# A hybrid decoder layer on one core: the order of the score products of each attention head, and where the copy of the head before is waited for

**Profile.** The page is one execution under the profiler, slowest core; times in us unless marked ns, Lnnn a source line. Parts: engine busy times, 40 slices in busy tenths (PEclk is TensorE's granted clock), DMA queues, the critical chain, the costliest instruction groups (busy, mean ns, idle before and its releaser), DMA issues.

```text
span 1773.8 us, 22623 instructions
## 1 busy us (share of the span) xinstructions
PE 1696.8 (96%) x7846; PEld 1367.2 (77%) x7846; DVE 1320.6 (74%) x1022; ACT 1073.8 (61%) x965; POOL 204.2 (12%) x190
## 2 busy tenths in 40 slices
PE   6999999999999699999999999999999999999995
PEld 5767766667888578888888888888888888888884
DVE  5772533435344579989998999899899989998993
ACT  6543224433232357777777776877677777777772
POOL 3300000000000101111112111211121111111110
PEclk9999998999999589999999999999999999999997
DMA  7323121012232669999999999999999999999993
GB/s 258 109 71 119 48 71 48 24 48 89 101 138 79 228 258 334 381 386 359 389 383 372 370 379 392 359 384 386 383 369 375 388 379 370 383 381 380 369 382 106
DMA packets 104872, 480.35 MB, mean 271 GB/s; under 512 B 10320, under 2 KB 10912, under 8 KB 72032
## 3 DMA queue, kind: packets, MB, share of 16 engines
q1 hardware_dynamic: 94864, 450.46, 66.6%
q0 software_dynamic: 8704, 24.75, 6.2%
q10 hardware_dynamic: 1264, 4.59, 0.7%
HBM read 466.58 MB, written 19.86 MB: 274 GB/s over the span
## 4 chain that ended last, share of the span: by engine, by line
PE 90%; DVE 4%; ACT 3%; issue 1%; DMA 0%; POOL 0%; POOLq 0%; ACTq 0%; DVEq 0%
PE ps L719 40%; PE ps L1231 20%; PE ps L740 20%; PE ps L1290 1%; PE ps L689 1%; PE ps L696 1%; PE ps L1302 1%; PE ps L1313 1%; PE ps L648 1%; PE ps L707 1%; PE ps L702 1%; PE ps L1242 1%; DVE wl L1369 1%; DMA xg<-hf_scratch,now 0%; PE ps L1261 0%
## 5 line engine op out<-in xcount | busy, mean ns | idle before, releaser
L802 DVE TENSOR_TENSOR el<-ring,eh 128x2048 fp32r<-128x2048 f32 x384 | 860.2, 2283 | 100.6 <-ACT eh L547 100.6
L547 ACT ACTIVATE eh<-ring 128x2048 fp32r<-128x2048 f32 x384 | 728.4, 1916 | 158.4 <-PE ps L719 109.1
L719 PE MATMUL ps<-eh,xh 128*128 128x512 f32 x1024 | 279.5, 395 | 3.0 <-DVE xl L862 3.0
L719 PE MATMUL ps<-el,xh 128*128 128x512 f32 x1024 | 275.4, 391 | 0.0
L719 PE MATMUL ps<-eh,xl 128*128 128x512 f32 x1024 | 274.5, 390 | 0.0
L719 PEld LDWEIGHTS ps<-eh,xh 128*128 128x128 f32 x1024 | 190.7, 189 | 48.8 <-DVE el L802 5.7
L719 PEld LDWEIGHTS ps<-el,xh 128*128 128x128 f32 x1024 | 193.4, 189 | 40.5
L719 PEld LDWEIGHTS ps<-eh,xl 128*128 128x128 f32 x1024 | 193.0, 189 | 40.3
L740 PE MATMUL ps<-eh,ah 128*128 128x512 f32 x512 | 161.9, 398 | 0.0
L1369 DVE TENSOR_TENSOR wl<-ring,wh 128x2048 fp32r<-128x2048 f32 x40 | 92.9, 2323 | 92.0 <-ACT wh L1080 92.0
L1231 PE MATMUL ps<-hh,wh 128*128 128x512 f32 x384 | 159.3, 415 | 0.0
(11 more groups left out here) (261 smaller groups left out, 1826.0 us busy)
## 6 DMA issues: line engine op xcount, KB each, us to landing
ring<-in_w_gate_up_dram SPq DMA_DIRECT2D x256, 1024.0 KB, 9.0
ring<-in_w_down_dram SPq DMA_DIRECT2D x128, 1024.0 KB, 8.6
ring<-in_w_in_dram SPq DMA_DIRECT2D x26, 1024.0 KB, 5.1
ring<-in_w_mem_kv_dram SPq DMA_DIRECT2D x4, 1024.0 KB, 6.9
ring<-in_w_o_dram SPq DMA_DIRECT2D x4, 1024.0 KB, 4.9
xm<-in_x_dram SPq DMA_DIRECT2D x4, 512.0 KB, 10.5
ring<-in_w_br_sb_dram SPq DMA_DIRECT2D x2, 1024.0 KB, 5.0
ring<-in_w_br_conv_dram SPq DMA_DIRECT2D x2, 1024.0 KB, 5.1
```

What stands on the lines that cost most here:

```text
L547: act.activation(eh[:, n % BUFS, :], ring[:, slot_of(e, n), :], ACT.Copy).then_inc(w_hi, 1)
L719: mm = pe.matmul(ps[:, n, :], x_[:, k, :], w_[:, k % BUFS, 512 * n:512 * n + 512], start=False, stop=(k == GU - 1 and z_ == 2))
L802: dve.tensor_tensor(el[:, n % BUFS, :], ring[:, slot_of(e, n), :], eh[:, n % BUFS, :].bitcast(F32), ALU.subtract).then_inc(w_lo, 1)
```

**Old kernel.**

| what | value |
|---|---|
| time, median of 3 runs | 1774.63 us (1772.31 to 1775.68) |
| profiled execution, its own time | 1775.94 us |
| its span | 1773.8 us |
| mean granted TensorE clock | 0.974 |
| PE busy | 1696.8 us (96%) |
| DVE busy | 1320.6 us (74%) |
| ACT busy | 1073.8 us (61%) |
| POOL busy | 204.2 us (12%) |
| chain of waits, PE's share | 90% |

**Computes.**

```python
SEQ = 512; SB_HEADS = 8; SB_HEAD_DIM = 64; MEM_TOKENS = 256; MEM_HEADS = 4; MEM_HEAD_DIM = 128

# stick-breaking attention, each head; causal is strict (key < query)
z = einsum('bhqd,bhkd->bhqk', q, k) * scale
log_stay = where(causal, log_sigmoid(-z), 0.0)
log_between = cumsum(log_stay, axis=3, reverse=True) - log_stay
w = where(causal, exp(log_sigmoid(z) + log_between), 0.0)
o = einsum('bhqk,bhkd->bhqd', w, v)

# memory attention, each head
sc = einsum('bshd,bmhd->bhsm', q, k) * (MEM_HEAD_DIM ** -0.5)
p = softmax(sc, axis=-1)
o = einsum('bhsm,bmhd->bshd', p, v)
```

**Change tried.** Scores are issued with the tile of bank 4 last. In `mscore` the order of the query tiles becomes 2, 3, 0, 1 (bank 5, then bank 4), and the wait for the copy of the head before stands ahead of tile 0 instead of ahead of all. In `z` the key tiles go 3, 2, 1, 0, and the wait for the copy stands ahead of tile 0. In its place at the start come waits for what the other banks still need: that ACT has read them (`mexp_done`, `w_done`), or for the first stick-breaking head the copy of the last but one memory head. `z_done` now counts twice for each head, after tile 2 and after tile 0, and ACT starts on tiles 2 and 3 after the first count. The products themselves, their number and their shapes are the same.

```diff
@@ ACT, soft
                     h, = x
-                    act.wait_ge(z_done, h + 1)
                     if h:
                         act.wait_ge(sp_done, 2 * h)
-                    for b, (lo, hi) in (((2, 3), (OFF[2], PACKED)), ((0, 1), (0, OFF[2]))):
+                    for n, (b, (lo, hi)) in enumerate((((2, 3), (OFF[2], PACKED)), ((0, 1), (0, OFF[2])))):
+                        act.wait_ge(z_done, 2 * h + n + 1)
                         for i in b:
                             e_ = act.activation(we[:, OFF[i]:OFF[i] + WIDTH[i]], ps[:, 4 + i, P * i:SEQ], ACT.Abs)
@@ PE, mscore
                     else:
-                        pe.wait_ge(om_saved, h)
-                    for t in range(NT):
+                        pe.wait_ge(mexp_done, h)
+                    for t in (2, 3, 0, 1):
+                        if h and t == 0:
+                            pe.wait_ge(om_saved, h)
                         mm = pe.matmul(ps[:, 4 + t // 2, (t % 2) * MEM:(t % 2 + 1) * MEM], qm[:, h, t * P:(t + 1) * P],
@@ PE, z
-                    if h == 0:
-                        pe.wait_ge(om_saved, MH)
-                    else:
-                        pe.wait_ge(o_saved, h)
-                    for i in range(NT):
+                    for i in reversed(range(NT)):
+                        if i == NT - 1:
+                            if h == 0:
+                                pe.wait_ge(om_saved, MH - 1)
+                            else:
+                                pe.wait_ge(w_done, NT * h)
+                        if i == 0:
+                            if h == 0:
+                                pe.wait_ge(om_saved, MH)
+                            else:
+                                pe.wait_ge(o_saved, h)
                         pe.matmul(ps[:, 4 + i, P * i:SEQ], kT[lo:lo + DH, h // 2, P * i:P * (i + 1)],
                                   qT[lo:lo + DH, h // 2, P * i:SEQ], start=True, stop=True)
                         mm = pe.matmul(ps[:, 4 + i, P * i:P * (i + 1)], identb[:, :], maskb[:, :], start=False, stop=True,
                                        skip_group_check=True)
-                    mm.then_inc(z_done, 1)
+                        if i % 2 == 0:
+                            mm.then_inc(z_done, 1)
```

**Forecast.** PE was taken to bound the kernel where the change acts; eleven waits for copies, 2.4 + 0.8 + 5.5 = 8.7 us, perhaps 9 in all, gave 1774.6 - 9 = 1765.6 us, range 1760 to 1771 us.

**Outcome.** Faster: a run takes 1.0% less time than it did.

The changed kernel takes 1755.05 us, median of 1753.43 to 1758.25, beside 1775.16 us of the kernel before: ratio 0.9895, 95% interval 0.988 to 0.991. That is 20.1 us less, where 9 were forecast and 1760 us was the lower bound of the range.

What follows compares the result with a forecast made beforehand.

Steps and rivals of the forecast that it cites:

- The stall at bank 4: PE waits at eleven head junctions for DVE's copy out of bank 4: 2.4 + 0.8 + 5.5 = 8.7 us off.
- Work of the other banks covers the wait: Other banks' scores fill the 0.8 us gap: over 1 us in stick-breaking heads, about 0.8 us in memory heads; new waits free.
- ACT's earlier start: In stick-breaking heads ACT starts the softplus earlier, which may take off part of PE's 1.4 us wait for sph.
- The row of 1.4 us: Recorded PE wait for sph in the stick-breaking heads, 1.4 us in total, of which a part may go.
- The clock: Attention heads: falls to the lower level, one priced at 3.4 us, may become fewer or more; nothing in the sum.
- the open side: The granted clock in the attention heads: other timing may bring fewer falls or more; one fall costs 3.4 us.
- more falls: Strongest way to a slower kernel: denser PE meets four more falls, 13.6 us, about 1779 us; chance of slower 0.03.
- No slower stage behind: Stages after the attention heads start earlier by the same amount, as PE bounds them too; no loss subtracted.

**Why the prediction came out too small.**

The main cause of the gain is the one that was forecast: PE no longer stands still at every head until the last head's output has been copied out of bank 4. With that wait alone put back ahead of all scores, the changed kernel took 1770.47 us instead of 1755.05 us. But the forecast of 1765.6 us, with a range of 1760 to 1771 us, was too high, because two effects beside the stall were sized at nearly nothing. The medians differ by 20.1 us; some 2 us of that is scatter between executions. In the means over all executions the kernel went from 1774.1 to 1756.1 us, 18.0 us. Taking as the clock's cost the span x (1 - mean granted clock), and as the rest the span x that clock, 11.3 us of it are of the rest, that is of waits, and 6.7 us of the clock. The forecast of 9 us had 8.7 us for the stall, 0.3 us for ACT and nothing for the clock.

**The stall at bank 4: right, and a little too small.** Each head's output leaves bank 4 by a DVE copy of 0.69 us, and before the change nothing of the next head's scores could start before it. The forecast was 8.7 us, from recorded waits of 0.8 us in eleven places. With only the wait moved back ahead of all scores the kernel took 1770.47 us, and its span without the clock's cost rose by 9.8 us. This is the largest part of the gain. The recorded idle of 0.78 us starts at the modelled end of the last matmul; from start to start a stick-breaking junction gave back 0.86 us, and a memory one 0.95 us (2.66 us from the head's output product to the next scores before, 1.71 us after), which makes 7 x 0.86 + 3 x 0.95 and 0.85 us for the junction between the two attentions: 9.7 us. The Trainium skill, in TensorE: Matmul & The Clock Gate, Step-by-step, says that the drain of one matmul overlaps the next one's fill in a stream and that only an isolated one pays for it. The 0.86 us given back for 0.78 us of recorded idle go the same way, though no run here measures the drain by itself.

**Work of the other banks covers the wait: right.** The forecast was that the scores of the other banks last longer than the copy. They do: PE's waits for the copies of a head's output (osb in the stick-breaking heads, om in the memory heads) are all gone, and the tile of 512 columns starts without a gap, 2.4 us after the first of the small scores. The waits put in for ACT's exponentials don't appear among PE's waits.

**ACT's earlier start: named, but undersized.** The prediction said that it may take off a part of the 1.4 us that PE was recorded to wait for sph, the operand that DVE makes from the softplus for the between step, and gave it 0.3 us. Counting the scores in two halves lets ACT begin with tiles 2 and 3 while PE still computes tiles 1 and 0. The between step then takes 2.90 us instead of 3.46 us, 0.57 us in each head without a fall of the clock. With the scores counted once again, at their end, the time was 1761.25 us and the span without the clock's cost rose by 3.8 us. The four kernels with and without each of the two parts can be set side by side. In mean time the parts add up: taking the wait away saved 13.7 us without the earlier start of ACT (1774.1 to 1760.4, the latter of only four executions) and 13.9 us with it (1770.0 to 1756.1), and the earlier start saved 4.1 us with the wait in place and 4.3 us without it. Without the clock's cost they don't: 7.5 or 9.8 us for the wait, 1.5 or 3.8 us for the earlier start, the lower figures where the other part was missing, in part because a slow clock hides waits of PE (in the kernel before, the wait for sph in three of eight heads, 1.7 us in all). The rest of that is within the scatter of the means, about 1 us each. The row of 1.4 us misled in two ways: a wait of 0.29 us was 0.45 us from start to start and 0.57 us over the whole step, and only five of eight heads showed it, since in the three others a slow clock had hidden it. Once the falls are gone all eight have it: in the kernel before with three products of 512 columns put into the gap, whose profile has no fall in the heads, the wait is 2.2 us in eight heads.

**The clock: the step that failed.** This term is the largest miss, 6.7 us against zero; ACT's earlier start is the second. The prediction saw the falls in the rows, called them the open side, said that they may become fewer or more, and put zero into the sum; only more falls were given a price. The cost fell. The mean cost of the clock is 45.7 us before and 39.0 us after. Before, three falls of 6.8 us lay in the heads; each started 2 to 3 us after the next scores had begun, behind the product with v and the stall. What ties it to that place is a kernel before with three full products thrown into the gap: nothing started earlier, the periods stayed at 18.4 us, and yet it took 1767.11 us, with a clock cost of 37.6 us beside 46.2 us. So what the array does in the gap bears on how often the clock falls, and that alone moved the clock's cost by 8.6 us. The profiles agree: between 150 and 410 us the low clock lasted 20.5 us in the kernel before and 3.4 us in this one, and 10.2 and 3.4 us in two profiles of the changed kernel. Single falls, though, come and go with the same code: the profile with full products has one of 3.4 us in a memory head, at 219 us, where its code is still that of the kernel before, which has none there.

Standing still is not all of it: two small products of 64 rows, which filled 0.55 us of the gap, left the cost at 45.1 us. The table sets the clock's cost beside the low stretch, the time from the start of the product with v to the end of the next scores where the clock was full. Each mean has a standard error of about 1 us, that of the row with ACT's start after all scores (four executions) 2.7 us.

| kernel | low stretch, us | in the gap | clock cost, us |
|---|---|---|---|
| before | 6.64 | stall | 45.7 |
| before, small products in the gap | 6.64 | small products, short stall | 45.1 |
| changed, wait for the copy ahead of all scores | 6.64 | stall | 43.1 |
| changed, small products added | 6.24 | small products | 37.2 |
| changed, ACT's start after all scores | 5.79 | none | 39.6 |
| changed | 5.78 | none | 39.0 |
| before, full products in the gap | 6.68, broken for 0.9 us | full products | 37.6 |

The rows fit a simple reading: light work in a row (products with v, a stall, scores of 64 rows) lets the clock fall, and the change shortened it by 0.86 us. This is a reading, not shown: a stretch of 6.24 us cost no more than one of 5.78 us. The length of that run, the rest of a stall and the length of a head change together in them, and which of these counts stays open. The low stretch was not lengthened back to 6.6 us without a stall, which would have told them apart.

The Trainium skill, in TensorE: Matmul & The Clock Gate, What's actually happening, says that the low clock is the default and activity lifts it. The trace agrees in the routing, where PE was busy for 27.4 of the 41.0 us at the low clock, and in the heads, where full products left no fall. The Trainium skill, in the same page under A second HAM failure mode: psum-queue depth-cycling, has short idles between groups of matmuls bring the clock down again and again. The stall of 0.78 us at each head fits that, but filling most of it with small products did not help, so here the idle is not shown to be the cause.

**No slower stage behind: right.** From the last product with v to the last unit it is 183.1 us in both kernels, and the experts take 1153.7 and 1154.2 us. Nothing was given back later. The 4.2 us by which the routing was shorter in the first profile of the changed kernel is not an effect: the same code took 42.1 us there in its second profile.

**What to carry to other kernels.**

Where a product must wait for a copy out of its bank, issue the products of the other banks first, and let the consumer start on the banks that are finished; the two together took off 11.3 us of waits here, and no stage paid for it. Read a stall from start to start of the matmuls around it and not from the recorded idle, and count a small wait in all its places: some are hidden only while something else is slow. Where the rows show the clock falling beside a stall, put what those falls cost into the range on the side of the gain too.

**What the runs showed of the hardware.**

- The granted clock fell to half (1.2 GHz) among products, with no wait of PE above 0.8 us anywhere in the stick-breaking heads. Discarded full products (three of 0.23 us in each of seven heads) took 7 us off the kernel's time, although nothing started earlier for them.
- While the clock is low, ACT and DVE catch up, as it doesn't slow them: in the kernel before, ACT's pass over 384 columns of the softplus took 525 to 527 ns at full clock and 522 to 524 ns at the low one, and DVE's copies out of bank 4 took 683 to 695 ns in all eight heads. A fall of 6.8 us cost a head 2.5 us (20.91 us beside 18.38) and hid its 0.57 us of waiting for sph.
- The clock's cost varied between 31 executions of the kernel before from 38.9 to 51.5 us, with times from 1769.82 to 1778.36 us, so a profile of one execution can't settle an effect of some us.
